# Splitting weight units on ScalarE and VectorE instead of GpSimd in a conv/mLSTM decoder layer

**Profiler page.** How to read it: one execution, slowest core, us unless ns; L and a number is a source line. 1 busy time by engine, 2 the same in 40 slices (tenths; PEclk the granted TensorE clock), 3 DMA queues, 4 the chain that set the end, 5 groups by cost and what they waited for, 6 DMA issues and landing times.

```text
span 3417.0 us, 47244 instructions
## 1 busy us (share of the span) xinstructions
PE 3167.0 (93%) x18860; PEld 3029.7 (89%) x18860; DVE 1597.9 (47%) x2811; ACT 465.6 (14%) x746; POOL 1020.0 (30%) x449
## 2 busy tenths in 40 slices
PE   8999999999968889879888997989998999999995
PEld 8999999999958778878787895789887999999995
DVE  5122233222276943973694397476344233232335
ACT  2000000000031122012112211322012000000001
POOL 1233333333312311321231142034332333333331
PEclk9999999999989999999999998999998999999997
DMA  6312121212121112212211221222210111111111
GB/s 221 106 62 74 61 74 61 74 61 68 49 75 41 44 42 68 70 34 60 74 50 42 68 70 51 60 103 93 108 50 25 44 44 44 47 43 43 43 43 59
DMA packets 83136, 217.63 MB, mean 64 GB/s; under 512 B 28352, under 2 KB 28480, under 8 KB 82496
## 3 DMA queue, kind: packets, MB, share of 16 engines
q1 hardware_dynamic: 83000, 215.86, 19.7%
q10 hardware_dynamic: 8, 0.00, 0.0%
HBM read 184.03 MB, written 31.81 MB: 63 GB/s over the span
## 4 chain that ended last, share of the span: by engine, by line
PE 73%; DVE 16%; issue 5%; DVEq 3%; POOL 1%; DMA 1%; ACT 1%; SPq 0%; ACTq 0%; POOLq 0%
PE slots L575 61%; DVE y L1072 12%; PE bank_x L637 3%; PE bank_x L758 2%; DVEq L1376 2%; PE bank_x L750 1%; PE bank_x L765 1%; PE bank_y L762 1%; PE bank_y L767 1%; DVE work L1100 1%; PE bank_y L637 1%; DMA w_raw<-w_units_dram 1%; PE bank_y L740 1%; PE bank_x L775 0%; PE bank_x L748 0%
## 5 line engine op out<-in xcount | busy, mean ns | idle before, releaser
L543 POOL TENSOR_TENSOR w_hi<-w_raw,one 128x1024 fp32r<-128x1024 f32 x220 | 437.9, 1990 | 2317.9 <-PE slots L575 2247.3
L575 PE MATMUL slots<-u_hi,w_hi 128*128 128x364 f32 (+1 forms) x4032 | 930.3, 339 | 53.0 <-DVE u_lo L1133 20.2
L575 PE MATMUL slots<-u_hi,w_lo 128*128 128x364 f32 (+1 forms) x4032 | 899.5, 332 | 0.0
L575 PE MATMUL slots<-u_lo,w_hi 128*128 128x364 f32 (+1 forms) x4032 | 898.4, 331 | 0.0
L575 PEld LDWEIGHTS slots<-u_hi,w_hi 128*128 128x128 f32 x4032 | 699.4, 191 | 81.4 <-issue 65.4
L575 PEld LDWEIGHTS slots<-u_hi,w_lo 128*128 128x128 f32 x4032 | 705.3, 190 | 9.2 <-issue 8.7
L575 PEld LDWEIGHTS slots<-u_lo,w_hi 128*128 128x128 f32 x4032 | 708.2, 191 | 0.0
L545 POOL TENSOR_TENSOR w_lo<-w_raw,w_hi 128x1024 fp32r<-128x1024 f32 x220 | 581.3, 2642 | 17.2
L1163 DVE TENSOR_TENSOR work<-work,slots 128x1092 f32<-128x1092 f32 x44 | 56.9, 1292 | 913.5 <-PE slots L575 913.5
L1072 DVE SCALAR_TENSOR_TENSOR y<-glu,dw_cur,y 128x1024 f32 (+1 forms) x240 | 344.7, 1436 | 9.1
L1072 DVE SCALAR_TENSOR_TENSOR x<-slots,m_g,x 128x728 f32<-128x728 f32 x368 | 257.8, 742 | 0.0
(11 more groups left out here) (219 smaller groups left out, 2187.4 us busy)
## 6 DMA issues: line engine op xcount, KB each, us to landing
w_raw<-w_units_dram SPq DMA_DIRECT2D x220, 512.0 KB, 3.6
ada<-ada_units_dram SPq DMA_DIRECT2D x72, 512.0 KB, 4.2
st<-state_dram SPq DMA_DIRECT2D x32, 257.0 KB, 3.7
C_s_out<-st SPq DMA_DIRECT2D x32, 257.0 KB, 3.6
x_keep<-x SPq DMA_DIRECT2D x1, 4368.0 KB, 12.7
ga_keep<-th SPq DMA_DIRECT2D x8, 546.0 KB, 5.6
gb_keep<-th SPq DMA_DIRECT2D x8, 546.0 KB, 5.6
th<-gb_keep SPq DMA_DIRECT2D x8, 546.0 KB, 4.6
```

The lines of the kernel that those rows point to most:

```text
L543: pool.tensor_tensor(w_hi[:, slot, :], w_raw[:, slot, :], one[:].to_broadcast([P, D]), ALU.mult).then_inc(w_hi_done, 1)
L575: last = pe.matmul(slots[:, s, g, 0:b - a], w_of(w), r[:, k, a:b], start=(k == 0 and q == 0), stop=(k == K - 1 and q == 2))
```

**Starting point.**

| What | Value |
| --- | --- |
| Median of 3 runs | 3418.69 us (3418.39 to 3423.59) |
| Profiled execution: span of the trace | 3417.0 us |
| Profiled execution: its own device time | not listed |
| PE busy | 3167.0 us, 93%, 18860 instructions |
| Weight loads of PE busy | 3029.7 us, 89% |
| VectorE busy | 1597.9 us, 47%, 2811 instructions |
| ScalarE busy | 465.6 us, 14%, 746 instructions |
| GpSimd busy | 1020.0 us, 30%, 449 instructions |
| DMA | 217.63 MB, 64 GB/s on average |

**Computes.**

```python
h = _rmsnorm(x, norm_ffn1) * (1 + sc1) + sh1
x = x + 0.5 * g1 * _swiglu(h, w1_gate, w1_up, w1_down)
u = _rmsnorm(x, norm_mix) * (1 + sc2) + sh2
p = u @ w_in + b_in
ca, cg, q, k, v, o, ga, gb, ip, fp = _split_cols(p)
glu = ca * jax.nn.sigmoid(cg)
y, conv_new = _causal_dwconv(glu, conv_buf, w_dw, b_dw)             # depthwise, width 31
a_out = jax.nn.silu(_layernorm(y, ln_conv_g, ln_conv_b)) @ w_conv_out
hm, C, n, m = _mlstm_chunkwise(heads(q), heads(k), heads(v), ip, jax.nn.log_sigmoid(fp), C0, n0, m0, chunk)
hm = _headnorm(hm, mh_norm)
b_out = (jax.nn.sigmoid(o) * hm) @ w_mlstm_out
z = jax.nn.sigmoid(ga) * a_out + jax.nn.sigmoid(gb) * b_out
x = x + g2 * (z @ w_out)
h = _rmsnorm(x, norm_ffn2) * (1 + sc3) + sh3
x = x + 0.5 * g3 * _swiglu(h, w2_gate, w2_up, w2_down)
```

**Modification.** GpSimd keeps only the tables it makes at the start. ScalarE makes w_hi by a copy (split_high), which takes over the waits for the load and for PE's unit n-2; VectorE makes w_lo (split_low) and waits for w_hi. Both stand at fixed places in the two streams, 220 of each:

- ScalarE: after each evacuation of a unit (gate, conv gate, the qkvo units), after a unit or part that another engine evacuates, at the start ahead of the first u_hi tiles, and ahead of and between the squares at the ends of stages.
- VectorE: two behind the second tile of the first norm; in the FFN ahead of and behind each product and behind every fourth residual; eight in the taps of each head, at taps 4, 8, ... 28 and at the end; behind each conv gate and value; in the second half of a head in the middle of a later unit's pieces and ahead of the last two pieces; in the tail behind each gated unit and each residual.

Neither PE's nor SP's stream is changed. The core of the diff, with one or two of the places of each kind:

```diff
         @block.gpsimd
...
-            def split(slot, first):
-                pool.wait_ge(w_in[slot], (unit() - slot) * 8 + 16)
-                if not first:
-                    pool.wait_ge(unit_done, unit(-1))
-                pool.tensor_tensor(w_hi[:, slot, :], w_raw[:, slot, :], one[:].to_broadcast([P, D]), ALU.mult).then_inc(w_hi_done, 1)
-                pool.wait_ge(w_hi_done, unit(1))
-                pool.tensor_tensor(w_lo[:, slot, :], w_raw[:, slot, :], w_hi[:, slot, :].bitcast(F32),
-                                   ALU.subtract).then_inc(w_split, 1)
-                unit.add()
-
-            split(0, True)
-            split(1, True)
-            with repeat(pool, N_UNITS // 2 - 1, (unit, 2)):
-                split(0, False)
-                split(1, False)
...
+            def split_high():
+
+                slot = ahead.n % 2
+                act.wait_ge(w_in[slot], (ahead() - slot) * 8 + 16)
+                if ahead.turn is not None or ahead.n >= 2:
+                    act.wait_ge(unit_done, ahead(-1))
+                act.activation(w_hi[:, slot, :], w_raw[:, slot, :], ACT.Copy).then_inc(w_hi_done, 1)
+                ahead.add()
...
-                with repeat(act, FG - 1, *jobs.per(12, 6, 6)):
+                    split_high()
+                with repeat(act, FG - 1, *jobs.per(12, 6, 6), (ahead, 6)):
                     gate()
+                    split_high()
                     up = jobs.take_unit()
+                    split_high()
                     for _ in range(2):
                         for _ in range(3):
                             jobs.take_part()
-                        _, done, _ = jobs.take_unit()
-                    act.wait_ge(unit_done, done)
+                        jobs.take_unit()
+                        split_high()
                     high(0, up)
                     gate()
+                    split_high()
                     high(1, jobs.take_unit())
-                for _ in range(2):
+                    split_high()
+                for half in range(2):
                     for _ in range(3):
                         jobs.take_part()
                     jobs.take_unit()
+                    if more and half == 0:
+                        split_high()
...
-            norm(0)
-            ffn()
-            norm(1)
+            def first_units():
+                split_high()
+                split_high()
+
+            norm(0, after_root=first_units)
+            ffn(True)
+            norm(1, after_squares=split_high)
...
             def section_a(h):
...
                     act.activation(tile3(qkvo[:, j, :]), bank3(s), ACT.Identity, bias=bias_of(h, j),
                                    scale=HD ** -0.5 if j < 2 else 1.0).then_inc(slot_free[s], 1)
+                    split_high()
...
+            def split_low():
+
+                slot = lows.n % 2
+                dve.wait_ge(w_hi_done, lows(1))
+                dve.tensor_tensor(w_lo[:, slot, :], w_raw[:, slot, :], w_hi[:, slot, :].bitcast(F32),
+                                  ALU.subtract).then_inc(w_split, 1)
+                lows.add()
...
             def conv_gate(t):
...
                 dve.tensor_scalar(th[:, t, :], th[:, t, :], 0.5, 0.5, ALU.mult, ALU.add)
+                split_low()
...
             def taps(h):
...
                     if j == CW // 2:
                         prelude(h)
+                    if j and j % 4 == 0:
+                        split_low()
                     dve.drain()
...
                 last.then_inc(taps_done, 1)
+                split_low()
...
             def section_b(h, n_units):
...
-                    for q in pieces_at(n_units, n):
+                    here = pieces_at(n_units, n)
+                    for m, q in enumerate(here):
+                        if m == len(here) // 2 and n and not (n_units == 8 and n <= 4):
+                            split_low()
                         piece(h, *q)
...
+                split_low()
                 piece(h, "p", NC - 1, 3)
                 piece(h, "s", NB - 1, 3)
```

More of the change, by code:

```diff
@@ L846, in _, with squares @@
             outs = [Tally(1), Tally(1)]
-            def squares(p):
+            ahead = Tally()
+            def split_high():
[5 more added lines that the diff above has]
+                ahead.add()
+            def squares(p, before=None):
                 for k in range(KT):
+                    if before:
+                        before(k)
                     if p > 0:
@@ L866, in root, with norm @@
                 act.activation(tile3(dst), bank3(s), ACT.Sqrt, bias=eps[:, 0:1]).then_inc(slot_free[s], 1)
-            def norm(p):
-                squares(p)
+            def norm(p, before=None, after_squares=None, after_root=None):
+                squares(p, before)
+                if after_squares:
+                    after_squares()
                 root(rstd)
+                if after_root:
+                    after_root()
                 sh = mods[:, 3 * p * KT:(3 * p + 1) * KT, :]
@@ L875, in norm, with ffn @@
                     act.activation(u_hi[:, k, NP:NT], tn[k % 2][:, NP:NT], ACT.Copy).then_inc(hi_ready, 1)
-            def ffn():
+            def ffn(more):
                 def gate():
@@ L1020, in _ @@
             act.wait_ge(x_out, 16)
-            with repeat(act, H - 1, *jobs.per(16, 16, 0), (xu, 65), (yu, 48), (steps, 16), *sx) as h:
+            with repeat(act, H - 1, *jobs.per(16, 16, 0), (xu, 65), (yu, 48), (steps, 16), (ahead, 16), *sx) as h:
                 section_a(h)
@@ L1056, in _ @@
                 act.activation(u_hi[:, k, :], z[:, k, :], ACT.Copy).then_inc(z_hi_done, 1)
+                split_high()
             for _ in range(KT):
                 jobs.take_unit()
-            norm(2)
-            ffn()
+            norm(2, before=lambda k: split_high() if k < KT - 1 else None, after_squares=split_high)
+            ffn(False)
+            assert ahead.n == N_UNITS, (ahead.n, N_UNITS)
             squares(3)
@@ L1110, in reciprocal_of_root, with norm @@
                 dve.drain()
-            def norm(p, after_sums=None, after_root=None):
+            def norm(p, after_sums=None, after_root=None, after_first=None):
                 reciprocal_of_root(after_sums)
@@ L1138, in norm @@
                     scaled(k)
+                    if k == 1 and after_first:
+                        after_first()
                     low(k - 1)
@@ L1154, in residual, with ffn @@
                     last.then_inc(final, 1)
-            def ffn(p, ada_too, before_last=None):
+            def ffn(p, ada_too, more, before_last=None):
                 def product():
@@ L1179, in down @@
                         residual(s, p, m, final)
+                        if m % 4 == 3 and (final is None or (more and m == 3)):
+                            split_low()
                         if final is not None and m:
@@ L1192, in ffn @@
                 extra = [(batch, 1)] if ada_too else []
-                with repeat(dve, FG - 1, *jobs.per(12, 6, 6), (prods, 2), *extra):
+                with repeat(dve, FG - 1, *jobs.per(12, 6, 6), (prods, 2), (lows, 6), *extra):
+                    split_low()
                     product()
+                    split_low()
                     down()
                     low(0)
+                    split_low()
                     product()
                     low(1)
+                    split_low()
                     if ada_too:
@@ L1232, in _, with first_units @@
                 sum_tile(k)
-            norm(0, after_root=last_mods)
+            def first_units():
+                split_low()
+                split_low()
+            norm(0, after_root=last_mods, after_first=first_units)
             def derive_others():
@@ L1476, in section_b @@
                         jobs.take_unit()
+                split_low()
                 piece(h, "p", NC - 1, 3)
                 piece(h, "s", NB - 1, 3)
-            with repeat(dve, H - 1, *jobs.per(16, 16, 0), (xu, 65), (yu, 48), (steps, 16), (heads, 1), (convs[0], 2), (convs[1], 2)) as h:
+            with repeat(dve, H - 1, *jobs.per(16, 16, 0), (xu, 65), (yu, 48), (steps, 16), (heads, 1), (convs[0], 2), (convs[1], 2), (lows, 16)) as h:
                 section_a(h)
@@ L1568, in _ @@
                 residual(s, 1, m, x_final)
+                if m < KT - 1:
+                    split_low()
                 if m:
@@ L1571, in _ @@
             sum_tile(KT - 1)
+            split_low()
             norm(2)
-            ffn(2, False)
+            ffn(2, False, False)
+            assert lows.n == N_UNITS, (lows.n, N_UNITS)
             sum_tile(KT - 1)
```

19 lines of the change are left out of this document (17 added, 2 removed).

**Forecast.** PE sets the pace nearly everywhere, but VectorE, standing still beside GpSimd, holds it up in the heads' first halves. Terms summed to -76.5 us, from a span of 3417.0 to 3340.5, so 3342 us on the runs' scale; range 3318 to 3378.

**Effect.** New time over old: 0.9735, so faster.

The changed kernel takes **3329.83 us** (median of 4 runs, 3327.99 to 3332.48) against 3418.70 for the kernel before: ratio 0.9735, interval 0.972 to 0.9749, 88.9 us less. The forecast was 3342, its range 3318 to 3378. The profiled execution has a span of 3329.3 us and took 3331.09, 1.8 us more.

The account below looks back on a forecast made before the run.

Parts of the forecast that it names:

- The mechanism: In the heads' taps VectorE stands still while GpSimd splits, losing 29.9 us per head ahead of the copy PE waits for.
- Rivals 1 and 4: 1: VectorE only gets more work, about 3481 us, 3%; 4: no change, PE held by something unseen, 3418 us, 2%.
- rival 3: Splits in the heads' second halves lengthen the chain between pieces and PE waits: about 3465 us, chance 5%.
- Rival 2: Splits late for PE in the heads' first halves, each of eight costing 2.2 us: 3371 us, chance 15%.
- PE's waits for the copy: PE's four waits for VectorE's copy behind the depthwise taps, 80.9 us before, fall to about 2 to 5 us each.
- Mixer's start and head 0: Third mixer unit's w_lo queues behind gate-row work, taps start 3.0 us later; head 0 in all -16.5 us.
- first FFN's end: ScalarE's square of tile 0 stands behind a split: +3.4 us (bounds 0 and 7), with -1.8 for hid_lo.
- start: Two splits ahead of VectorE's first u_lo cost 2.6 us, less 0.8 at the first pair: +1.8 us.
- The last head's second half: One wait of 3.6 us goes, a split without a gap costs about 0.7: -3 us, besides -2.1 at the norm chain.
- The first halves: Heads 1 to 3, taps: -29.9 standing still, +10.4 splits, +4.2 first wait, so -15.3 us each, -45.9 together.
- The tail: Tail and second FFN together, from shorter splits at the pairs, final hid_lo and third norm's sums: -6.1 us.
- The second halves and the turns of the head loop: Splits fall into gaps at no cost, norm chain -3.0, last split +0.9: -2.1 us per head; SP's later weight load 0.

Follow-up runs that it names:

- e1_spare: The changed kernel with useless GpSimd work on a scratch area, 15 instructions of the two old shapes per head, in the heads' first halves: 3441.25 us.
- e7_heads: The kernel before with the change in the first halves of the heads alone, 32 of 220 units, the rest still split by GpSimd: 3342.44 us.
- e6_double: The changed kernel with each of the eight w_lo subtracts in the taps of a head made twice: 3375.81 us.
- e12_dense: The changed kernel with one w_lo subtract in the last head's second half made five times instead of once: 3338.30 us.
- e3_pool_hi: The changed kernel with w_hi made by GpSimd again and w_lo still by VectorE: 3393.51 us.
- e11_copy: The changed kernel with useless GpSimd work in the taps, mainly one-operand copies of a 128 x 1024 scratch area: 3386.49 us.
- e5_mixer: The changed kernel with the third mixer unit's w_lo made in the middle of the gate-row work instead of behind it: 3325.31 us.

**Why the prediction was right, and where its sizes were off.**

**The mechanism** was the forecast's: VectorE stood still beside GpSimd, in the taps above all. e1_spare brings the loss back with GpSimd's work alone, e7_heads gains 70.9 of its 73.8 us (between the traces) in the four first halves, and e6_double shows that VectorE's time there is PE's time. Rivals 1 and 4 are excluded, and rival 3 too: the second halves did not get longer. The Trainium skill's page "SBUF — State Buffer", section "SBUF: two separate sides", says that VectorE and GpSimd share one pair of ports as an exclusive lock that the engine coming first holds for its whole instruction, and that VectorE needs it for instructions with two SBUF inputs when GpSimd's instruction reads SBUF. By that rule hid_lo is held up and the residual out of PSUM is not, and the groups above agree (2222 to 1293 ns, 967 to 967).

**The price of a subtract** was taken at 1.3 us; it takes 1.22 and, with its drain, 1.3 among the taps. The copy on ScalarE was taken at 1.05 and is 1052 ns. The wait for the first w_hi in heads 1 to 3, forecast at 4.2 us, is 4.06, 4.84 and 4.60. Rival 2, splits at 2.2 us, is out. PE's waits for the copy were forecast at 2 to 5 us each and are 0.85, 0.84, 0.84 and 3.81. **Splits in the FFN loops** cost nothing, as forecast.

**Mixer's start and head 0, first FFN's end, start:** within 1.4 us of their terms, with the 13.7 us wait where about 14 was forecast.

**The last head's second half** is the term that was mis-sized: "- 3, between - 8 and + 5" with 2.1 for the norm chain, against - 10.3. I costed one wait of 3.6 us at about its length and put what stands behind it at nothing. The busy times of the kernel before with the wait at the end of the first row and the 21 us behind it in the second, and the changed kernel (third row) over the same products as in the second:

```profile
2108.00:2124.00 16.00, 11.94 (x63) 8.84 (x61) 10.44 (x29) 3.56 (x11) 4.23 (x2) 1.00 0.15 33
2124.16:2145.51 21.35, 20.70 (x84) 15.14 (x84) 7.47 (x33) 5.55 (x15) 0.00 (x0) 0.68 0.40 127
2052.18:2068.93 16.75, 14.96 (x85) 10.79 (x85) 7.53 (x34) 6.39 (x16) 0.00 (x0) 1.00 0.01 1
```

The same products take 21.35 us at a granted clock of 0.68, partly at the level of 1.2 GHz, and 16.75 at 1.00: 4.6 us. With 3.4 us of the wait itself (0.2 is left), 1.5 of the norm chain and 0.8 in other places, mostly another stretch at the lower clock, that is the 10.3. From the copy to the tail's first u_lo this stretch takes 145.8 us in the kernel before and 145.3 in e7_heads, which have the wait, 144.9 in e12_dense, which has another, 142.9 in e3_pool_hi, which has one of 1.8 us, and 135.5 in the changed kernel. A wait is not all that lowers the clock there: the other runs, without a wait over 0.9 us ahead of the norm chain, have 135.5 to 140.2, and why it fell in some of them stays open.

**The first halves** gave 3.5 us more than forecast, and VectorE's own time accounts for it. From the first tap to the copy, heads 1 to 3 became 16.4, 15.5 and 16.1 us shorter where 15.3 was forecast: 29.8 to 30.0 us of standing still went, eight subtracts brought 9.8 us of busy time in place of 10.4 and the first wait 4.1 to 4.8 in place of 4.2, and other instructions gave 0.3 to 0.6. Head 0 gave 20.4 us in the same way and started its taps 2.6 later. PE's clock doesn't explain it: ahead of the wait for the copy it was 0.98 to 1.00 in both kernels.

**The tail** gave 3.0 us more, of which its waits make up 0.3. Behind w_out's second wait, which fell from 3.04 to 1.66 us, the next 20 or so products gained 2.7 us; the clock over the 80 us there went from 0.95 to 1.00. That the clock makes up these 2.7 us was read from the rows, not tested; smaller shifts of both signs are left.

**The second halves and the turns of the head loop.** The turns were not in the forecast: + 2.4 and + 2.1 us, from the weight load that now waits for VectorE's last split. The sentence that SP's later weight load costs 0 was wrong there. That the row of the table still comes out near its forecast is luck: the first products behind the copy, which in the kernel before follow a wait of 17 to 26 us at a clock of 0.56 to 0.59, took 2.4, 1.2 and 2.4 us less, and the forecast had nothing for them either.

**What to carry to other kernels.**

An engine that is not on the critical path can still be what the critical engine waits for, without any semaphore: compare the mean of one shape of instruction where the other engine works with the mean where it rests, before asking who is busiest. Here eight splits of GpSimd, 34 us of its work undisturbed (1.89 + 2.36 us each), cost VectorE 29.9 us in the taps of a head, whose instructions read two operands from SBUF, so that a saturated VectorE gained by taking the work over. A wait of 2.9 us on PE in the last head's second half (e12_dense) cost about three times its length, and a transfer released late can land in a loop's turn and hold up the instructions that are fetched there.

**What the runs showed of the hardware that was not expected.**

- The standing still goes both ways and needs no second operand on GpSimd's side. GpSimd's copies of 128 x 1024 in e11_copy took 1.04 us where they came first, and 1.87 to 2.12 where a tap was under way. Its two-operand instructions took 1.89 and 2.36 us at the start of the kernel before, beside a VectorE reciprocal of one operand, which lasted 6.95 us with them as it does without, and up to 2.98 us beside taps in e1_spare.
- One wait of 2.89 us on PE was followed by 12 us at a granted clock of 0.56 and 12 at 0.87; the clock was 1.00 ahead of it. In e5_mixer it fell to 0.72 over 12 us in the same stage with no wait over 0.8 us.
- A head loop's turn takes 2.7 to 3.2 us where its first packet of instructions starts within 0.6 us, and 5.2 to 5.5 where the packet starts 2.6 to 2.9 us into it. In the changed kernel two transfers issued 0.9 and 1.5 us ahead of head 0's turn keep the DMA engines at a share of 0.94 through it.
